# Folding the squares on VectorE before TensorE sums them, in a decoder layer on eight cores

## The edit

The eight rows of squares of a block are added in pairs on VectorE, eight to two, in place (rows 0-1 + 2-3, 4-5 + 6-7, then the two results), and TensorE sums two rows instead of eight. This holds for all norms but f1 and the last block of fin. In the last block of the second feed-forward, the sum for the block before comes after the second unit instead of the fourth, and its scalings are spread between the additions. In the first block of weights, the sums of f1 come one unit sooner, and the second half of the first weight block is asked for once a part of x has landed. The last block of the output is stored in four parts instead of two. In the first units of the mixing, the last norm comes after the pa unit, and the attention's placing of the sample sequences counts a norm as 2 instead of 8.

```diff
--- before.py
+++ after.py
@@ -65,9 +65,19 @@
     for i, s in enumerate(order):
         for o in range(8):
             yield (name, s, o)
-            if o == 3 and i:
+            if o == 1 and i:
+                yield ("fold", nxt, order[i - 1])
+            if nxt == "fin" and i == len(order) - 1:
+
+                if o == 1:
+                    yield ("nrm", nxt, order[i - 1])
+                if o in (3, 4, 5, 7):
+                    yield ("scale", order[i - 1], (3, 4, 5, 7).index(o))
+            elif o == 3 and i:
                 yield ("nrm", nxt, order[i - 1])
         yield ("sq", nxt, s)
+        if (nxt, s) == (nxt, order[-1]) and nxt != "fin":
+            yield ("fold", nxt, s)
 
 
 def ffn_steps(f):
@@ -82,10 +92,10 @@
                         yield ("sq", "f1", 0)
                         yield ("nrm", "f1", 0)
                 for u in range(4):
-                    yield ("in", ti, bi, s, u)
-                    if f == 1 and (ti, bi) == (0, 0) and i < 4 and u == (0 if i else 1):
+                    if f == 1 and (ti, bi) == (0, 0) and i < 4 and u == (0 if i else 2):
                         yield ("sq", "f1", i + 1)
                         yield ("nrm", "f1", i + 1)
+                    yield ("in", ti, bi, s, u)
                 if f == 2 and (ti, bi, i) == (0, 0, 0):
                     yield ("nrm", "f2", 0)
             if f == 1 and (ti, bi) == (0, 1):
@@ -108,9 +118,9 @@
         for i in range(4):
             yield ("cc", s, i)
             yield ("ch", s, i)
+            yield ("pa", s, i)
             if (s, i) == (0, 0):
                 yield ("nrm", "mi", 4)
-            yield ("pa", s, i)
             yield ("cb", s, i)
             if s == 1:
 
@@ -147,7 +157,7 @@
     while at < last:
         body.extend(dense[at])
         at += 1
-    cost = {"xq": 8, "xo": 8, "sc": 4, "av": 6, "nrm": 8, "sq": 0}
+    cost = {"xq": 8, "xo": 8, "sc": 4, "av": 6, "nrm": 2, "sq": 0, "fold": 0}
     total = sum(cost[x[0]] for x in body)
     n = run = 0
     for step in body:
@@ -408,6 +419,19 @@
                     pe.wait_ge(sq_made, key + (k // 2,))
                 ins = t.matmul(b[:, 0:n], lhsT=ones1[:], rhs=sq[:, k, 0:n], start=(k == 0), stop=(k == 7))
             ins.then_inc(*group.mark(("nrm",) + key))
+
+        def folded_sum(key, n):
+            b = take(("nrm",) + key, act_ln)
+            pe.wait_ge(folded, key)
+            for k in range(2):
+                ins = t.matmul(b[:, 0:n], lhsT=ones1[:], rhs=sq[:, k, 0:n], start=(k == 0), stop=(k == 1))
+            ins.then_inc(*group.mark(("nrm",) + key))
+
+        def norm_sum(stage, s):
+            if stage == "f1" or (stage, s) == ("fin", ORDER_B[-1]):
+                ones_sum((stage, s), NS[s])
+            else:
+                folded_sum((stage, s), NS[s])
 
         def unit(key, freed_by, blk, col, rhs, s, normed=None, n_k=8):
 
@@ -797,6 +821,17 @@
                 if k % 2:
                     ins.then_inc(*h_made.mark(key + (k // 2,)))
 
+        def fold_squares(stage, s):
+
+            key = (stage, s)
+            n = NS[s]
+            for to, of, q in ((0, 2, 1), (4, 6, 3)):
+                dve.wait_ge(sq_made, key + (q,))
+                v.tensor_tensor(out=sq[:, to:to + 2, 0:n], in0=sq[:, to:to + 2, 0:n], in1=sq[:, of:of + 2, 0:n],
+                                op=ALU.add).then_inc(*dve_step.mark(("fold", stage, s, q)))
+            dve.wait_ge(dve_step, ("fold", stage, s, 3))
+            v.tensor_tensor(out=sq[:, 0:2, 0:n], in0=sq[:, 0:2, 0:n], in1=sq[:, 4:6, 0:n], op=ALU.add).then_inc(*folded.mark(key))
+
         def memory_norm():
             r = rstd_of(("kv", 3))
             dve.wait_ge(rstd_made, ("kv",))
@@ -826,8 +861,14 @@
 
         def ffn(f):
             for step in ffn_steps(f):
+                if step == ("nrm", "fin", ORDER_B[-2]):
+                    continue
                 if step[0] == "nrm":
                     norm_apply(*step[1:])
+                elif step[0] == "scale":
+                    norm_apply("fin", step[1], (step[2],))
+                elif step[0] == "fold":
+                    fold_squares(*step[1:])
                 elif step[0] == "kvn":
                     memory_norm()
                 elif step[0] == "xk":
@@ -1058,6 +1103,7 @@
 
         half = [ap.rearrange("p (k c) -> p k c", k=8) for ap in (wsl[0][:, :], wts_d[0:128, :])]
         g.dma_start(out=half[0][:, :, 0:256], in_=half[1][:, :, 0:256]).then_inc(*w0_in.mark("half"))
+        pool.wait_ge(x_in[0, 1], (0, 1))
         g.dma_start(out=half[0][:, :, 256:512], in_=half[1][:, :, 256:512]).then_inc(*w_in[0].mark(0))
         sent[0] = 1
         pool.wait_ge(x_in[3, 1], (3, 1))
@@ -1123,10 +1169,12 @@
         sp.wait_ge(act_copy, ("us", 4, 3))
         s.dma_start(out=nc_p.rearrange("p (g r) -> p g r", g=4), in_=uhist).then_inc(*st_st.mark("last"))
         for i in ORDER_B:
-            for half in range(2):
-                i_, _, o_ = x_part(i, 4 * half, 4 * half + 4)
-                sp.wait_ge(h_made, ("fin", i, 2 * half + 1))
-                s.dma_start(out=o_, in_=i_).then_inc(*y_st.mark((i, half)))
+            parts = 4 if i == ORDER_B[-1] else 2
+            for part in range(parts):
+                k0, k1 = 8 * part // parts, 8 * (part + 1) // parts
+                i_, _, o_ = x_part(i, k0, k1)
+                sp.wait_ge(h_made, ("fin", i, k1 // 2 - 1))
+                s.dma_start(out=o_, in_=i_).then_inc(*y_st.mark((i, part)))
 
         s.wait_ge(kv_st.sem, kv_st.n)
         s.wait_ge(st_st.sem, st_st.n)
```

More of the change, by code:

```diff
@@ L350, in build_program @@
     sq_made = Tally(sem("act_square_done"))
+    folded = Tally(sem("dve_squares_added"))
     act_ln = Tally(sem("act_ln_done"))
@@ L370, in build_program @@
     y_st = Tally(sem("dma_y_out"), 16)
-    tallies = [group, act_out, dve_out, sq_made, act_ln, rstd_made, h_made, act_copy, dve_step, mixed, const_made, kv_made,
+    tallies = [group, act_out, dve_out, sq_made, folded, act_ln, rstd_made, h_made, act_copy, dve_step, mixed, const_made, kv_made,
                init_in, poolw_in, w0_in, mem_in, st_in, kv_st, st_st, y_st] + w_in + list(x_in.values()) + k_in + v_in
@@ L459, in ffn @@
                 if step[0] == "nrm":
-                    ones_sum(step[1:], NS[step[2]])
+                    norm_sum(*step[1:])
                 elif step[0] == "kvn":
@@ L984, in mix @@
                     norm_apply(*step[1:])
+                elif kind == "fold":
+                    fold_squares(*step[1:])
                 elif kind == "scale":
```

## The program it belongs to

```python
def _rms(x, g):
    xf = x.astype(jnp.float32)
    y = xf * lax.rsqrt(jnp.mean(xf * xf, axis=-1, keepdims=True) + EPS)
    return (y * g.astype(jnp.float32)).astype(x.dtype)

def _swiglu_half(x, g, w_in, w_out):
    h = _rms(x, g)
    gate, up = jnp.split(h @ w_in, 2, axis=-1)
    return x + 0.5 * ((jax.nn.silu(gate) * up) @ w_out)

def _layer(...):
    x = _swiglu_half(x, g_ffn1, w_ffn1_in, w_ffn1_out)
    z = _rms(x, g_mix) @ w_mix_in          # pooled windows and a gated convolution
    ...
    x = x + jnp.concatenate([p, cb * yc], axis=-1) @ w_mix_out
    x = _cross_attn(x, g_xq, w_xq, w_xo, mem_k, mem_v)
    x = _swiglu_half(x, g_ffn2, w_ffn2_in, w_ffn2_out)
    return x, ...
y = _rms(x, g_final)
```

## Baseline

| | before |
|---|---|
| time, median of 3 runs (us) | 1423.11 (1422.53 to 1423.89) |
| the profiled execution: its time, and the span of its slowest core (us) | 1423.46, 1421.9 |
| spans of the eight cores (us) | 1417.3 to 1421.9 |
| TensorE matmuls, busy | 1379.4 us (97%), 7948 |
| of these the sums with ones (L409) | 44.9 us, 208 |
| VectorE, busy | 567.2 us (40%), 1021 |
| ScalarE, busy | 375.2 us (26%), 719 |
| squares on ScalarE (L607) | 89.1 us, 100 |
| scalings on VectorE (L795), to hT and to xT | 95.2 us and 23.7 us |
| chain that ended last, share on TensorE | 90% |

### Profiler output for the unedited kernel

How to read it: one execution, slowest core, us unless ns; L and a number is a source line. 1 busy time by engine, 2 the same in 40 slices (tenths; PEclk the granted TensorE clock), 3 DMA queues, 4 the chain that set the end, 5 groups by cost and what they waited for, 6 DMA issues and landing times.

```text
span 1421.9 us, 21541 instructions; the slowest of 8 cores (1417.3 to 1421.9 us)
## 1 busy us (share of the span) xinstructions
PE 1379.4 (97%) x7948; PEld 736.0 (52%) x7948; DVE 567.2 (40%) x1021; ACT 375.2 (26%) x719; POOL 44.4 (3%) x86
## 2 busy tenths in 40 slices
PE   4899999999999999999999999999999999999996
PEld 1355555555555555555555555555555555555553
DVE  2523522234222267876562246532432224322266
ACT  4631021100111134444334545421001110011232
POOL 0000000000000000000001111000000000000000
PEclk9999999999999999999999999999999999999998
DMA  8822072210712203003614787311131130311023
GB/s 211 187 35 47 15 134 47 43 31 1 148 30 50 41 17 60 17 1 60 120 30 76 137 141 133 74 23 30 31 60 30 30 54 7 59 30 31 0 103 150
DMA packets 21428, 89.75 MB, mean 63 GB/s; under 512 B 3792, under 2 KB 6992, under 8 KB 15440
## 3 DMA queue, kind: packets, MB, share of 16 engines
q0 software_dynamic: 13600, 66.20, 26.8%
q1 hardware_dynamic: 7152, 22.12, 4.6%
q10 hardware_dynamic: 576, 0.07, 0.0%
HBM read 142.97 MB, written 11.60 MB: 109 GB/s over the span
## 4 chain that ended last, share of the span: by engine, by line
PE 90%; DVE 3%; DMA 3%; issue 2%; ACT 2%; DVEq 0%; SPq 0%; ACTq 0%; POOLq 0%
PE ps L423 84%; PE ps L409 2%; DMA wsl<-wts 2%; DVE hT L795 1%; PE ps L516 1%; PE ps L527 1%; DMA xT<-x 1%; DVE xT L795 1%; PE ps L508 1%; PE ps L452 0%; PE ps L558 0%; PE ps L540 0%; DVE Z L929 0%; DVE xT L816 0%; ACT rstd L622 0%
## 5 line engine op out<-in xcount | busy, mean ns | idle before, releaser
L423 PE MATMUL ps<-hT,wsl 128*128 128x440 bf16 (+1 forms) x4800 | 899.0, 348 | 11.8 <-DVE hT L795 11.0
L423 PEld LDWEIGHTS ps<-hT,wsl 128*128 128x128 bf16 x4800 | 468.1, 98 | 429.5 <-issue 23.5
L423 PE MATMUL ps<-U,wsl 128*128 128x440 bf16 (+1 forms) x2080 | 385.6, 347 | 0.0
L861 DVE TENSOR_TENSOR U<-ps,sg 128x440 bf16<-128x440 f32 (+1 forms) x220 | 133.9, 611 | 482.2 <-PE ps L423 479.3
L423 PEld LDWEIGHTS ps<-U,wsl 128*128 128x128 bf16 x2080 | 203.4, 98 | 178.9
L654 ACT ACTIVATE sg<-ps 128x440 f32<-128x440 f32 (+1 forms) x220 | 116.7, 533 | 600.4 <-PE ps L423 593.7
L816 DVE SCALAR_TENSOR_TENSOR xT<-ps,xT 128x440 f32<-128x440 f32 (+1 forms) x240 | 143.6, 609 | 137.1 <-PE ps L423 136.4
L795 DVE SCALAR_TENSOR_TENSOR hT<-xT,gains_sb,rstd 128x440 bf16<-128x440 f32 (+1 forms) x160 | 95.2, 665 | 79.8 <-ACT rstd L624 79.8
L607 ACT ACTIVATE sq<-xT 128x880 bf16<-128x880 f32 (+1 forms) x100 | 89.1, 923 | 100.4 <-DVE xT L816 56.5
L409 PE MATMUL ps<-sq,ones 128*128 128x440 bf16 (+2 forms) x208 | 44.9, 351 | 18.2 <-ACT sq L607 17.8
L1045 POOL DMA_DIRECT2D wsl<-wts x47 | 24.9, 531 | 1102.0 <-PE ps L423 1042.5
(11 more groups left out here) (64 smaller groups left out, 317.3 us busy)
## 6 DMA issues: line engine op xcount, KB each, us to landing
wsl<-wts POOLq DMA_DIRECT2D x43, 1024.0 KB, 8.9
Z<-ck POOLq DMA_DIRECT2D x16, 512.0 KB, 5.7
Z<-cv POOLq DMA_DIRECT2D x16, 512.0 KB, 8.2
xT<-x SPq DMA_DIRECT2D x16, 440.0 KB, 12.2
y<-xT SPq DMA_DIRECT2D x8, 880.0 KB, 3.5
wsl<-wts POOLq DMA_DIRECT2D x4, 768.0 KB, 7.4
xT<-x SPq DMA_DIRECT2D x4, 416.0 KB, 8.7
y<-xT SPq DMA_DIRECT2D x2, 832.0 KB, 3.5
```

Of the source, the lines that this page charges most:

```text
L423: ins = t.matmul(b[:, 0:n], lhsT=wsl[blk % 4][:, k * 512 + col:k * 512 + col + 128], rhs=rhs[:, k, C0[s]:C0[s] + n], start=(k == 0), stop= ...
L861: v.tensor_tensor(out=U[:, jl, c0:c0 + n], in0=bank(key)[:, 0:n], in1=sg[sgs.index.get(key, 0)][:, 0:n], op=ALU.mult).then_inc(*dve_out.ma ...
```

## Forecast, written ahead of the run

TensorE was taken to bound the kernel where the change acts. Saving 21.2 us, less 2 us of waits, with the last block's wait eating its saving, plus about 1 us at the end and 1.5 at the start: 1402.5 us, range 1398 to 1410.

## Timing with the edit

The edit saved 1.3% of the run time.

The changed kernel takes 1405.0 us (1404.37 to 1405.19) against 1422.82 us: ratio 0.9873, 95% interval 0.9853 to 0.9892, or 17.8 us less.

The account below looks back on a forecast made before the run.

Parts of the forecast that it names:

- Nineteen sums shortened by 1.12 us each: Sums ahead of mixing, attention, second feed-forward and output: two matmuls instead of eight save 21.2 us, nearly all on the path.
- VectorE keeps up: With the fold, VectorE's block takes 11.3 to 12.6 us against 12.26 on TensorE, so it just keeps up.
- Waits for folds 2 us, and 2.5 us in the last block: Some sums wait, 2 us off; in the last block TensorE stands about 2.5 us, eating the saving there.
- About 1 us gained at the end: Last block: tail additions run earlier and the last store is smaller, about 1 us gained in all.
- Perhaps 1.5 us at the start: Start of the kernel: a sum one unit sooner lets Ln begin sooner, gaining perhaps 1.5 us.
- The strongest way to a slower kernel: Folded sums: additions at 1.08 us, every sum waits for its whole fold, 40 us, giving 1463 us; slower had chance 0.03.

## Looking back

### Why the prediction was right, with the gain put 2.8 us too high

The forecast was 1402.5 us, 20.6 us less, in a range of 1398 to 1410; measured were 1405.0 us, 17.8 us less. **The main cause of the gain is the fold, the additions on VectorE that leave TensorE two rows of squares to sum instead of eight: it takes 114 of TensorE's 7948 matmuls out of stages that TensorE bounds. With the fold alone, all else as before, the kernel took 1410.1 us instead of 1423.3, 13.2 us less; with all else changed and no fold it took 1417.9, 5.3 us less.**

That the number came so near is in part luck. Three steps lead from the kernel before to the changed one. All parts but the fold gained 5.3 us (1423.3 to 1417.9), where the forecast had 2.5. Two-row sums without the additions gained 19.0 us more (to 1398.9), where it had 21.2. The additions, with the waits for them and what followed the waits, cost 6.1 us (to 1405.0), where its total holds 3.1. So the first error hides about half of the other two. (The steps add up to 18.2 us from the 1423.3 us of the kernel before beside these runs; against the 1422.8 us measured beside the changed kernel the change gained 17.8.)

- *Nineteen sums shortened by 1.12 us each, 21.2 us, nearly all of it on the path.* The mechanism was right and the size nearly: 19.0 us without the additions. The five sums ahead of the attention, for one, gave 5.0 of 5.6 us.
- *VectorE keeps up, with additions of 0.6 to 1.08 us.* It does, at the low bound: an addition of 880 bf16 elements took 609 ns, beside 618 ns for 440 in float32. The Trainium skill (VectorE: DVE Perf Modes, "What auto-detection actually checks") says that tensors all of 16 bits run at double rate; the trace agrees, with these two numbers. VectorE was busy 30 us more, and 15 of 19 sums found their fold done.
- *Waits for folds 2 us, and 2.5 us in the last block, where the sum now comes after the second unit of matmuls.* This is the mis-sized term, in two ways. First, in the adding: with 2.5 us as a cost of its own the terms give 21.2 - 2 - 2.5 + 1 + 1.5 = 19.2 us; the 20.6 us of the forecast comes out only if that wait costs no more than the 1.12 us that its shorter sum saves. Second, in what followed the wait. The waits themselves were foreseen, 4.6 us of them in the trace (2.0 us in three places and 2.6 us in the last block). What was not foreseen is that TensorE comes out of the longest wait at a lower clock: on six of eight cores the 48 matmuls behind it took 9.7 to 10.3 us instead of 8.6. With the last block's sum put back behind the fourth unit, wait and lower clock both went, and the mean time from the last sample values to the end fell by 3.6 us: 2.6 for the wait, about 1, the remainder, for the clock.
- *About 1 us gained at the end.* 1.4 us, as the kernel without the fold shows in its last stretch (525.7 instead of 527.15 us). The earlier sum that came with these spread scalings was a loss once the sum had to wait for a fold.
- *Perhaps 1.5 us at the start.* Too low: 2.3 to 2.9 us. From the start to the memory keys, two kernels with the old start took 174.3 and 174.7 us and four with the new one 171.4 to 171.9. There the blocks of the first feed-forward follow one another as a rule every 9.1 us where it was 9.7, because the next block's sum no longer stands behind a unit that waits for scalings.
- *Not in the forecast: the last sum ahead of the mixing.* Moving one unit in front of it looked like a change of order with nothing on it. With the fold alone, the sum there waits 2.22 us and five of eight cores fall to the lower clock behind it; with the unit moved the wait is 0.81 us and no core falls. The fold alone gave 1.5 us between the memory values and the first pool projection, with this move 3.9 us.

The strongest way to a slower kernel, every sum waiting for its whole fold, did not come about: additions took 0.6 us and not 1.08, and a sum stands two units, 3 us of TensorE's own work, behind its fold as a rule.

What stays open: how the 2.3 to 2.9 us at the start divide between the earlier sums and the later request for the second half of the first weights, and how the 1.4 us at the end divide between the spread scalings and the smaller last store. They were not tried one by one, nor was the moved unit put back alone. Why some cores keep their clock behind the same wait no run shows.

### What to carry to other kernels

A reduction over partitions by a matrix of ones costs TensorE as much per row as a product does: eight matmuls took 1.49 us, 64 matmuls of products 11.89 us. Where TensorE bounds a stage and VectorE has room, adding rows there first can be worth nearly all of the matmuls saved: here 19.0 us when nothing waited for the additions, and 12.9 us (1417.9 to 1405.0) with them as placed. Most of the difference lies in where the sums stand: with the last one two units later 3.6 us came back, and ahead of the mixing three units between the last squares and the sum left 0.8 us of wait, two left 2.2. When a step moves earlier and gets a longer input chain in the same change, count the units between again: in the last block an eight-row sum after the second unit waited for nothing, and the folded sum in the same place cost 3.6 us.

### What the runs showed of the hardware

TensorE's granted clock fell from 2.4 to 1.2 GHz behind a wait of 2.62 us in the changed kernel (six of eight cores, granted 0.64 over the next 4 us on one of them) and behind one of 2.22 us in the kernel with the fold alone (five of eight; core 5: 0.57 over 4 us, core 3 kept 1.00). It did not fall on any core behind a wait of 0.81 us in the changed kernel, nor behind one of 1.2 us there at a pool projection (the 32 matmuls behind it took 6.11 us on all eight cores, as 32 of the same shape did elsewhere at full clock). The same wait in the same program thus costs a core 2.6 us or up to 4.3 us. A two-source addition of bf16 rows on VectorE ran at about twice the elements per time of float32: 880 in 609 ns against 440 in 618 ns.
